# A front stage with paced weight casts, earlier loads of x, gelu from ScalarE's table, g folded into w_in, and decay squares on ScalarE

## The edit

GpSimd issues the weight casts in 46 pieces of 128 rows, four a block from block 1 on and the last 14 (of w_down) in the first 97 steps of the main part. SyncE issues the loads of x for block b + 2 within block b, behind the stores of K and of Q, and the store of g ahead of that of K; it loads w_down at step 124 of the main part, no longer at its start, and waits there for the casts of w_gate and w_up at step 112. ScalarE evicts G through `Gelu_apprx_tanh`, squares the rows of x behind the evictions of G, and squares the decays. The gain g of the first norm is multiplied into w_in by VectorE in 40 operations, which makes the eviction of the turned rows a copy. The polynomial of gelu, its tanh and its product go.

```diff
@@ -326,12 +326,9 @@
-    for m in range(4):
+    for m in range(8):
         load_x(m)
     for b in range(NB + 2):
-        if b + 1 < NB:
-            for s in range(4):
-                load_x(4 * b + 4 + s)
         if 2 <= b:
@@ -341,18 +338,24 @@
         if b < NB:
+            sp.wait_ge(k.s_eva, evictions(GROUPS * b + 7, ACT_KINDS))
+            sp.dma_start(out=k.g_s[:, :, blk(b)], in_=k.Gb[b % 2][:]).then_inc(k.d_gst, 16)
             sp.wait_ge(k.s_evd, evictions(GROUPS * b + 11, DVE_KINDS))
             sp.dma_start(out=k.k_s.rearrange("h p t -> p h t")[:, :, blk(b)], in_=k.kst[b % 2][:]).then_inc(k.d_kst, 16)
+            if b + 2 < NB:
+                load_x(4 * b + 8)
+                load_x(4 * b + 9)
         if b < NB:
...
             sp.dma_start(out=k.q_s.rearrange("h p t -> p h t")[:, :, blk(b)], in_=k.qst[b % 2][:]).then_inc(k.d_qst, 16)
+            if b + 2 < NB:
+                load_x(4 * b + 10)
+                load_x(4 * b + 11)
             sp.wait_ge(k.s_eva, evictions(GROUPS * b + 19, ACT_KINDS))
...
                          in_=k.vst[b % 2][:].rearrange("p h i d -> p h (i d)")).then_inc(k.d_vst, 16)
-            sp.wait_ge(k.s_gate, b + 1)
-            sp.dma_start(out=k.g_s[:, :, blk(b)], in_=k.Gb[b % 2][:]).then_inc(k.d_gst, 16)
     for sem in (k.d_ast, k.d_ust, k.d_hst, k.d_kst, k.d_qst, k.d_vst, k.d_gst):
@@ -372,7 +375,7 @@
         if b == 0 and c == 0:
-            pe.wait_ge(k.d_win[kind], 32)
+            pe.wait_ge(k.s_win, DC * (idx // NH + 1))
         if n >= 4:
@@ -427,7 +430,7 @@
                 act.wait_ge(k.d_gst, 16 * (b - 1))
-            act.copy(out=k.Gb[b % 2][:, c, :], in_=k.pj[n % 4][:]).then_inc(k.s_eva, 1)
+            act.activation(out=k.Gb[b % 2][:, c, :], in_=k.pj[n % 4][:], func=AF.Gelu_apprx_tanh).then_inc(k.s_eva, 1)
         elif kind == "Q":
@@ -465,10 +468,10 @@
                        bias=k.cst[:, CC_CSH + col:CC_CSH + col + 1]).then_inc(k.s_exp, 1)
-
-    def tanh_of_gelu(b):
-        act.wait_ge(k.s_t1, b + 1)
-        act.activation(out=k.T1[:], in_=k.T1[:], func=AF.Tanh, scale=0.5).then_inc(k.s_gel, 1)
+        act.wait_ge(k.s_exp, q + 1)
+        if b and p == 1:
+            act.wait_ge(k.d_ust, 16 * b)
+        act.activation(out=k.W[:, d * NH + c, :], in_=k.A[:, d * NH + c, :], func=AF.Square).then_inc(k.s_a2, 1)
@@ -476,17 +479,16 @@
         for s in range(4):
+            if b < NB:
+                evict(b, 4 + s)
+        for s in range(4):
             if b + 1 < NB:
                 square(4 * (b + 1) + s)
-            if b < NB:
-                evict(b, 4 + s)
         for idx in range(10, GROUPS):
...
                 gates(b - 1, GATES_AFTER[idx])
-        if b < NB:
-            tanh_of_gelu(b)
@@ -560,9 +562,15 @@
             dve.wait_ge(k.s_fil, GROUPS * (b - 1))
-        dve.tensor_tensor(out=k.nT[b % 2][:, :, s * P:(s + 1) * P], in0=k.ptr[m % 2][:],
-                          in1=k.prm[:, PC_G1:PC_G1 + DC].unsqueeze(2).to_broadcast([P, DC, P]),
-                          op=ALU.mult).then_inc(k.s_nT, 1)
+        dve.tensor_copy(out=k.nT[b % 2][:, :, s * P:(s + 1) * P], in_=k.ptr[m % 2][:]).then_inc(k.s_nT, 1)
+
+    def scale_weights(kind):
+
+        dve.wait_ge(k.d_win[kind], 32)
+        for j in range(DC):
+            w = k.win[:, j, COL0[kind]:COL0[kind] + TB]
+            dve.tensor_scalar(out=w, in0=w, scalar1=k.prm[:, PC_G1 + j:PC_G1 + j + 1], scalar2=None,
+                              op0=ALU.mult).then_inc(k.s_win, 1)
@@ -574,22 +582,21 @@
-    def gate_of_output(b):
-        dve.wait_ge(k.s_gel, b + 1)
-        dve.scalar_tensor_tensor(out=k.Gb[b % 2][:], in0=k.T1[:], scalar=1.0, in1=k.Gb[b % 2][:], op0=ALU.add,
-                                 op1=ALU.mult).then_inc(k.s_gate, 1)
-
     dve.memset(k.H[:, :, 0:1], 0.0).then_inc(k.s_carry, 1)
...
     take_turned(3)
+    scale_weights("X")
     edge_count = 0
...
                 evict(b, c)
+        if b == 0:
+            scale_weights("G")
+            scale_weights("K")
         if b <= NB:
@@ -610,6 +617,9 @@
             evict(b, 11)
+        if b == 0:
+            scale_weights("Q")
+            scale_weights("V")
         for p in range(8):
@@ -617,8 +627,19 @@
                     scale(4 * (b + 1) + 2 + p // 2)
-        if b < NB:
-            gate_of_output(b)
+
+
+def cast_pieces(k, pool, first, last):
+
+    for n in range(first, last):
+        if n < 8:
+            src, dst, sem, r = k.w_out_d, k.w_out_b, k.d_cast_out, n
+        elif n < 24:
+            src, dst, sem, r = ((k.w_gate_d, k.w_gate_b, k.d_cast_gate, (n - 8) // 2) if n % 2 == 0 else
+                                (k.w_up_d, k.w_up_b, k.d_cast_up, (n - 8) // 2))
+        else:
+            src, dst, sem, r = k.w_down_d, k.w_down_b, k.d_cast_down, n - 24
+        pool.dma_start(out=dst[r * P:(r + 1) * P, :], in_=src[r * P:(r + 1) * P, :]).then_inc(sem, 16)
@@ -637,38 +658,6 @@
         pool.tensor_copy(out=k.XCb[:, c, :], in_=k.XC[:, c, :]).then_inc(k.s_xcb, 1)
-
-    def square_of_decay(b, p):
...
-    def gelu_inner(b, part):
...
-    def cast_weights(b):
@@ -685,25 +674,16 @@
             cast(b - 1, 1)
+            cast_pieces(k, pool, 4 * (b - 1), 4 * (b - 1) + 2)
         if b + 1 < NB:
...
             rstd(4 * b + 7)
-        if b < NB:
-            gelu_inner(b, 0)
         if late:
             cast(b - 1, 2)
-            square_of_decay(b - 1, 0)
-        if b < NB:
-            gelu_inner(b, 1)
         if late:
             cast(b - 1, 3)
-            square_of_decay(b - 1, 1)
-        if b < NB:
-            gelu_inner(b, 2)
         if late:
-            for p in range(2, 8):
-                square_of_decay(b - 1, p)
-        cast_weights(b)
+            cast_pieces(k, pool, 4 * (b - 1) + 2, 4 * b)
@@ -849,15 +829,11 @@
     sp.dma_start(out=k.gfin[:], in_=k.gfin_d).then_inc(k.d_gfin, 16)
-    sp.wait_ge(k.d_cast_down, 16 * 11)
-    sp.dma_start(out=k.wd[:], in_=k.w_down_b.rearrange("(f p) n -> p f n", p=P)).then_inc(k.d_wd, 16)
     for s in range(4):
...
     load_lru(k, sp, 1)
-    sp.wait_ge(k.d_cast_out, 64)
-    sp.wait_ge(k.d_cast_gate, 64)
-    sp.wait_ge(k.d_cast_up, 64)
+    sp.wait_ge(k.d_cast_out, 16 * DC)
     load_pair(k, sp, 0)
@@ -869,6 +845,12 @@
     for step in range(PLAN.steps):
+        if step == 112:
+            sp.wait_ge(k.d_cast_gate, 16 * DC)
+            sp.wait_ge(k.d_cast_up, 16 * DC)
+        if step == 124:
+            sp.wait_ge(k.d_cast_down, 16 * FC)
+            sp.dma_start(out=k.wd[:], in_=k.w_down_b.rearrange("(f p) n -> p f n", p=P)).then_inc(k.d_wd, 16)
         if step in lru_loads and lru_loads[step] + 2 < NH * NB:
@@ -1149,8 +1131,7 @@
             dve.wait_ge(k.s_fill, group_at("O", i - 1, 3, 1).n + 1)
-        dve.scalar_tensor_tensor(out=k.yb[:, c, :], in0=k.lh[n % 2][:], scalar=0.5, in1=k.lg[n % 2][:], op0=ALU.mult,
-                                 op1=ALU.mult).then_inc(k.s_y, 1)
+        dve.tensor_tensor(out=k.yb[:, c, :], in0=k.lh[n % 2][:], in1=k.lg[n % 2][:], op=ALU.mult).then_inc(k.s_y, 1)
@@ -1212,6 +1193,9 @@
             rstd_heads(heads[step])
+        if step % 32 == 0 and step < BSTEP:
+            pool.wait_ge(k.s_p, step + 1)
+            cast_pieces(k, pool, 32 + 4 * (step // 32), 36 + 4 * (step // 32) if step < 96 else 24 + FC)
...
```

More of the change, by code:

```diff
@@ L1258, in build_nc @@
         k.s_hcar = sem("carry_back")
+        k.s_win = sem("weights_scaled")
         k.s_fill, k.s_free, k.s_tanh, k.s_ss, k.s_rr = sem("filled"), sem("taken"), sem("tanh"), sem("sum_sq"), sem("rstd_h")
@@ L1300, in build_nc @@
                 k.H = right(st, "H", [P, NH, TB + 1])
-                k.T1 = right(st, "T1", [P, NH, TB])
                 k.Gb = [right(st, "Gb%d" % i, [P, NH, TB], BF16) for i in range(2)]
```

## The program it belongs to

```python
n = rms_norm(h, attn_norm_g)                    # (S, 1024), S = 4096
q, k, v, xr, gr = split(n @ w_in)               # five parts of 512 columns
y_attn = diff_attention(q, k, v, ...)           # 4 heads, T5 bias, two softmaxes
xc = conv4(xr)                                  # depthwise, offsets -2..+1
# for each direction (forward, backward):
r, i = sigmoid(blockdiag(xc, w_r)), sigmoid(blockdiag(xc, w_i))
a = exp(-8 * r * softplus(-lam))
u = sqrt(1 - a**2) * (i * xc)                   # then the scan h = a*h + u
y_lru = gelu(gr) * (h_fwd + h_bwd)              # jax.nn.gelu, the tanh form
h = h + concat([y_attn, y_lru]) @ w_out
n2 = rms_norm(h, ffn_norm_g)
h = h + (silu(n2 @ w_gate) * (n2 @ w_up)) @ w_down      # d_ff = 2816
return rms_norm(h, final_norm_g)
```

## Where the time went without the edit

| | |
|---|---|
| device time, median of 3 | 2814.66 us (2813.21 to 2969.17) |
| profiled execution, its own time | 2813.21 us |
| its span, slowest core | 2812.2 us (cores 2781.4 to 2812.2) |
| granted TensorE clock, cores | 0.935 to 0.939 |
| TensorE, VectorE, ScalarE, GpSimd busy | 2365.6, 1393.1, 1478.9, 349.3 us |
| first and last projection matmul | 63.9 and about 606 us |
| first DMA issue of the main part | 672.4 us |
| VectorE's operations of the front, summed over its rows | 416 us |
| TensorE's operations of the front, summed over its rows | 391 us |
| gelu's tanh (L471) and its last product (L579), in 8 blocks | 15.5 and 18.3 us |
| an f32 product with 128x512 output on VectorE elsewhere (L1059) | 685 ns |

### Its profile

One profiled execution on the slowest core, in us unless ns is written; L12 is line 12 of the kernel. 1 busy time (PEld: TensorE's weight loads), 2 busy tenths in 40 slices (PEclk: granted clock), 3 DMA queues, 4 the chain that ended last, 5 costly groups with the idle time before them and its releaser, 6 DMA issues.

```text
span 2812.2 us, 48916 instructions; the slowest of 8 cores (2781.4 to 2812.2 us)
## 1 busy us (share of the span) xinstructions
PE 2365.6 (84%) x17030; PEld 1227.3 (44%) x17030; DVE 1393.1 (50%) x1771; ACT 1478.9 (53%) x1598; POOL 349.3 (12%) x417
## 2 busy tenths in 40 slices
PE   2863755733688999999999999999998999999898
PEld 0421322311354555555555545555554455455443
DVE  1673765863334454544544355455435444544343
ACT  1442634545685665566566556655665565566310
POOL 1441433531000000000100010000001000100000
PEclk9987877966898999999999999999999999999999
DMA  8258465565542553454345345433433452444142
GB/s 147 68 135 118 152 96 153 112 164 186 170 121 77 151 148 105 112 149 135 101 135 159 104 129 157 144 107 115 141 123 109 129 166 94 131 142 122 67 129 66
DMA packets 319291, 356.52 MB, mean 127 GB/s; under 512 B 15032, under 2 KB 241464, under 8 KB 318304
## 3 DMA queue, kind: packets, MB, share of 16 engines
q1 hardware_dynamic: 312512, 328.22, 38.3%
q0 software_dynamic: 6544, 25.17, 7.1%
HBM read 319.67 MB, written 78.23 MB: 141 GB/s over the span
## 4 chain that ended last, share of the span: by engine, by line
PE 64%; DVE 3%; issue 3%; ACT 3%; SPq 2%; DMA 0%; POOL 0%; DVEq 0%; ACTq 0%; POOLq 0%
PE ps_x L981 23%; PE ps_o L933 15%; PE ps_x L987 11%; PE ps_s L920 11%; PE ps_x L972 4%; ACT sb_PT L1016 2%; DVE sb_PT L1096 1%; SPq L840 1%; ACT sb_P L1011 1%; PE ps_x L976 0%; PE ps_x L920 0%; DVE sb_oo L1106 0%; DVE sb_ga L1059 0%; SPq L829 0%; DVE sb_n2T L1051 0%
## 5 line engine op out<-in xcount | busy, mean ns | idle before, releaser
L1016 ACT ACTIVATE sb_PT<-ps_s,sb_farb 128x1024 bf16<-128x1024 f32 x788 | 879.7, 1116 | 599.9 <-PE ps_s L920 599.5
L981 PE MATMUL ps_x<-sb_n2T,sb_wr 128*128 128x512 bf16 x2816 | 703.3, 383 | 18.5 <-DVE sb_ga L1059 12.1
L933 PE MATMUL ps_o<-sb_vr,sb_PT 128*128 128x129 bf16 x8192 | 647.6, 223 | 15.7 <-DVE sb_PT L1096 11.2
L933 PEld LDWEIGHTS ps_o<-sb_vr,sb_PT 128*128 128x128 bf16 x8192 | 543.8, 99 | 257.1 <-issue 64.1
L920 PE MATMUL ps_s<-sb_qb,sb_kr 64*128 64x512 bf16 x1920 | 380.1, 391 | 98.6 <-DMA sb_vr<-v_s 49.9
L981 PEld LDWEIGHTS ps_x<-sb_n2T,sb_wr 128*128 128x128 bf16 x2816 | 235.7, 98 | 351.3 <-issue 142.8
L388 PE MATMUL ps_pj<-sb_nT,sb_win 128*128 128x512 bf16 x1024 | 252.9, 406 | 124.4 <-ACT sb_Gb L430 105.0
L1059 DVE SCALAR_TENSOR_TENSOR sb_ga<-sb_tg,ps_x 128x512 f32<-128x512 f32 x176 | 120.6, 685 | 461.9 <-ACT sb_tg L1024 461.8
L987 PE MATMUL ps_x<-sb_wd,sb_actT 128*128 128x512 bf16 x1408 | 348.1, 381 | 0.0
L1096 DVE TENSOR_TENSOR sb_PT<-sb_P,sb_strip 128x1024 bf16<-128x1024 f32 x184 | 224.2, 1223 | 230.1 <-ACT sb_P L1011 171.9
L1011 ACT ACTIVATE sb_P<-ps_s 128x1024 f32<-128x1024 f32 x172 | 176.5, 1026 | 156.7 <-PE ps_s L920 145.2
(11 more groups left out here) (102 smaller groups left out, 1929.8 us busy)
## 6 DMA issues: line engine op xcount, KB each, us to landing
sb_wr<-w_gate_b SPq DMA_DIRECT2D x88, 512.0 KB, 5.0
sb_wr<-w_up_b SPq DMA_DIRECT2D x88, 512.0 KB, 6.3
sb_vr<-v_s SPq DMA_DIRECT2D x128, 260.0 KB, 3.8
sb_kr<-k_s SPq DMA_DIRECT2D x128, 256.0 KB, 3.2
sb_strip<-gvx_scr SPq DMA_DIRECT2D x32, 576.5 KB, 5.5
sb_xt<-x SPq DMA_DIRECT2D x32, 512.0 KB, 7.4
sb_hblk<-x SPq DMA_DIRECT2D x32, 512.0 KB, 4.6
sb_wr<-w_out_b SPq DMA_DIRECT2D x32, 512.0 KB, 4.8
```

Source lines behind the costliest of these rows:

```text
L933: m = pe.matmul(out_region(k, r), lhsT=k.PT[g % NPT][:, w, s * P:(s + 1) * P], rhs=vc[:, kt % KT_CHUNK, 0:129], start=(kt == 0 and r % 3 = ...
L981: m = pe.matmul(bank(k, g), lhsT=slot[:].rearrange("p (j n) -> p j n", j=DC)[:, j, cols], rhs=k.n2T[:, j, :], start=(j == 0), stop=(j == D ...
L1016: act.activation(out=k.PT[g % NPT][:], in_=src, func=AF.Exp, bias=k.farb[:, h, side:side + 1]).then_inc(k.s_p, 1)
```

## Timing with the edit

Change in run time: -4.3%.

The changed kernel takes 2693.5 and 2696.1 us against 2813.2 to 2817.3 before: ratio 0.9573, 95% interval 0.9545 to 0.9600, faster. Its profiled execution is the one of 2693.47 us, span 2692.2 us on core 7. Times of single runs given here leave out executions in which one die ran at a lower granted clock.

What follows compares the result with a forecast made beforehand. Front (about 672 us) held by TensorE waits on late loads of x among cast bursts, blocks mostly by VectorE; the rest, some 2,090 us, by TensorE. 2814.7 - 127 (front) - 25 (V chunk) = 2663 us, 8 in 10 between 2625 and 2710.

Steps and rivals of the forecast that it cites:

- TensorE's four long waits behind the eviction of G: Front, larger projection group: four TensorE waits, 105.0 of 124.4 us idle, really loads of x; all 105 us removed.
- An undisturbed block takes 52.6 us and falls to 50: Front, away from the stalls: block of 334.89 - 282.30 = 52.6 us, mostly VectorE's, estimated at 50; 8 x 2.6 = 21 us less.
- 7 were forecast: Front, block 0: scaling w_in adds about 7 us.
- 21 - 7 = 14: Front: 21 us less from eight shorter blocks, minus about 7 us added by scaling w_in in block 0.
- The front's tail gains 8 us: End of the front: a gain of 8 us, counted in the front's 127 us.
- ScalarE at 44 us a block stays under TensorE's 49: Front: ScalarE gains 64 squares and a table load a block, 63 us, minus 15.5 of tanh: some 44, below TensorE's 49.
- the 818 taken for it: Front: time in ns assumed for each of the 64 squares that ScalarE gains.
- The gated input at 1304 ns: Front, VectorE: gated inputs run at 1304 ns beside GpSimd's squares, a like operation takes 685; perhaps 38 us saved.
- the squares share no table with tanh and exp: Way to no gain: each square costs two table loads of 1.28 us, 164 us in all, time about 2827 us.
- The fourth V chunk comes 25 us sooner without w_down's load: Main part's start: TensorE waited 49.9 us for a V chunk behind w_down's load; moved to step 124, about 25 us sooner.
- The 25.9 us of the load of w_down: Main part's start: time to landing of w_down's 5632 KB, ahead of the V chunk.
- 127 + 25 = 152 us: Whole kernel: front 105 + 21 + 8 - 7 = 127 us less, V chunk at the main part's start 25 us sooner.

## Looking back

### Why the prediction was right in direction and 30 us too low

Forecast were 2663 us, 8 in 10 between 2625 and 2710; measured were 2693.5 and 2696.1.

The main cause of the gain is the pacing of the weight casts. Before, each matrix was cast in one burst, and a 512 KB load of x issued beside it took 54.9 us to land; in pieces it took 13.8. With the pacing alone the kernel took 2717 to 2728 us, where the kernel before took 2818 to 2830 beside it, and the front (from the first eviction of X to the main part's first DMA issue) fell from 594.2 to 508.3 us in the median of the cores, 86 us of the 118 of the whole change.

- **TensorE's four long waits behind the eviction of G are waits for x, and 105 us go.** Right in kind. No wait for x is left after the first four rows, and TensorE waits no longer behind the eviction of G. But the loads' earlier issue is not what removed the waits: alone it left 2782 to 2786 us, since the burst then held the stores of a and u, for which ScalarE waited 111.0 us. On top of the pacing it is worth 8 us of front. The 105 us are those of the slowest core; over the cores the waits were 79.9 to 105.0, median 93.7. Pacing and earlier loads together, every engine's work as before, took 594.2 - 500.5 = 93.7 us off the median front: about 82 up to the last block's fourth copy of X and about 11 behind it.
- **An undisturbed block takes 52.6 us and falls to 50, 21 us in eight blocks.** Both numbers are wrong. The 52.6 us were counted from a square of x right behind a stall of 52.68 us to the next block's square, and by then part of the block's work was done. From copy of X to copy of X the kernel before has blocks of 58.9 us, and with pacing and earlier loads alone they took 59.4, VectorE busy for 111 of 126 us. After the change they take 54.8, not 50. So the start was 6.8 us too low and the end 4.8 too low, and that the errors nearly cancel is luck. The engines' part, with the scaling of w_in in block 0 (TensorE waited 8.9 us for it, 7 were forecast), took about 22 us off the median front up to the last block's copy of X, where the forecast had 21 - 7 = 14.
- **The front's tail gains 8 us.** No reason was given for it. From the last block's fourth copy of X to the main part the median core took 122.2 us before, 111.3 with pacing and earlier loads alone and 108.9 after the change: 13.3 us, most of it again from the DMA side. Before, ScalarE had waited 22.1 to 26.3 us there for a store of a.
- **ScalarE at 44 us a block stays under TensorE's 49 and is not a limit.** This step failed. ScalarE was busy only 38.5 us of 54.8 (its square took 631 ns, not the 818 taken for it), but a sum of busy time does not say where the engine stands on the chain. VectorE's scans and convolution come first, then ScalarE's eight gates one after the other, each now with a square of 0.63 us; VectorE's gated inputs wait for them, and the copy of the next block's last turned rows stands behind the last gated input. VectorE in the changed kernel (start us, us [idle before]):

```profile
369.26 0.69 DVE L582 SCALAR_TENSOR_TENSOR sb_IX<-sb_ti,sb_XC 128x512 bf16<-128x512 bf16 x1 [1.77 <-ACT sb_ti L461]
372.67 0.69 DVE L582 SCALAR_TENSOR_TENSOR sb_IX<-sb_ti,sb_XC 128x512 bf16<-128x512 bf16 x1 [2.72 <-ACT sb_ti L461]
373.28 0.68 DVE L565 COPY sb_nT<-ps_ptr 128x1024 bf16<-128x1024 bf16 x1
```

With the squares back on GpSimd the block fell to 52.0 to 52.3 us and the kernel to 2672 to 2680 us. The rest of the engines' part (gelu's table, the folding of g and the place of the store of g, which no run separates) is thus worth more than the forecast gave the whole: 500.5 - 460.2 = 40 us of front, of which the squares on ScalarE give 16 back.

- **The gated input at 1304 ns is slow because of GpSimd.** Right, but the squares do not look like the main part of it: with the polynomial gone (and g folded) and the squares still on GpSimd it took 857 ns, with neither 694. No run took the squares away alone. The Trainium skill, *SBUF — State Buffer*, section *Who interferes with whom*, says that a VectorE instruction with two SBUF inputs contends with a GpSimd instruction that reads SBUF. The 1304, 857 and 694 ns agree in direction.
- **That the squares share no table with tanh and exp, the stated way to no gain.** It did not happen. ScalarE loads one more table a block for gelu, 1283 ns, one ahead of the block's first exponential as before one ahead of its first tanh, and none between tanh, exponential and square after that. The Trainium skill, *ScalarE: Activation LUTs*, section *What ACT_TABLE_LOAD costs*, gives the same 1283 ns for the load and about 1380 ns of drain with it. The trace agrees with the load and shows no such drain: in the changed kernel a load starts at 341.56 us, right behind a tanh, and the exponential at 342.86, 1.30 us later.
- **The fourth V chunk comes 25 us sooner without w_down's load.** This is the mis-sized term and most of the 30 us. The 49.9 us were two waits: 32.3 us from the last work of the front to the first K/V chunk, issued ahead of the load of w_down, and 17.6 us at the fourth chunk. So at most 17.6 were to be had there. Of them 1.5 came on the profiled cores, 3.7 in the median of eight (19.9 to 16.1), and the main part as a whole kept none of it (2140.2 and 2140.9 us). The 25.9 us of the load of w_down were its time to landing beside other transfers and not what it takes from them: all transfers of the stretch took 50.2 us of the 16 engines' time with it and 37.7 without, pieces aside, 13 us less (an estimate from the packets' shares). And the change put four cast pieces of w_down, 7.3 us by the same count, into that very stretch; the queues, full in both, moved 220 to 228 GB/s in place of 307 to 361. With these pieces issued later the wait was 7.2 us and the kernel took 2686 to 2687 us; with the other first loads moved behind the fourth chunk it was 6.0 us with 2.7 us more later on, 2685 to 2688 us.

The sum on the slowest cores: forecast 127 + 25 = 152 us off the span, measured 120.0 (2812.2 to 2692.2). The front gave 672.4 - 547.3 = 125.1, and the main part was 2139.8 us on core 5 before and 2144.9 on core 7 after, 5.1 longer; core 7 alone has 2144.4 and 2144.9, so this is another core being the slowest and not a cost of the change.

Left open: why the fourth V chunk's wait was only 9.6 to 11.1 us in the run with the casts paced alone, though it has the same cast pieces and loads there. Its queues moved 256, 244 and 369 GB/s in the three 10 us windows where the changed kernel moved 220, 228 and 308. Its cores began their main parts over 16 us, those of the changed kernel over 8 and those of the kernel before over 31; whether cores that load at the same time slow each other is untested, and may be part of the 307 to 361 GB/s of before as well.

### What to carry to other kernels

Weight casts by DMA that need no hurry should go out in pieces: here a burst that filled the DMA engines delayed the loads and stores issued beside it to 55 us, and moving the loads ahead only made the next stores the victims. Measure a block's length where several follow each other without a stall, and before work is moved to an engine with idle time, follow which of its instructions the next block waits for. Waits that the profile sums for a line should be looked at one by one, and room made in a full queue should not be filled by the same change.

### What the runs showed of the hardware

- Full DMA queues do not mean one rate. Over 10 us windows at DMA shares of 0.93 to 1.07 they moved 220 and 228 GB/s with four cast pieces of 256 KB (f32 to bf16) among the loads, 291 and 305 without them, 307 and 361 with w_down's large load in their place.
- Under a burst of four casts of 1408 KB the issuing engine is held as well: SyncE took 40.2 us to issue the store of u, against 0.5 us for the store of h at 299 us, once the burst was over.
- One VectorE scaling of 128x1024 (f32 to bf16), 0.73 to 0.77 us in 22 of its 32 occurrences, took 4.00 us where a GpSimd product of 128x2048 ran for 3.60 us beside it. VectorE and GpSimd of the run with the casts paced and the loads early, the engines' work as before:

```profile
361.09 4.00 DVE L561 TENSOR_SCALAR sb_nb<-sb_xt,sb_stat 128x1024 bf16<-128x1024 f32 x1
...
372.28 0.77 DVE L561 TENSOR_SCALAR sb_nb<-sb_xt,sb_stat 128x1024 bf16<-128x1024 f32 x1
```

```profile
360.95 3.60 POOL L677 TENSOR_TENSOR sb_T<-sb_Gb 128x2048 f32<-128x2048 bf16 x1
```

- ScalarE's square of 128x512 f32 took 631 ns, the exponential of the same size from bf16 817.
